# First norm of a transformer layer on eight cores: squares grouped and rooted on GpSimd, variance products moved into the first up product

**Profile.** How to read it: one execution, slowest core, us unless ns; L and a number is a source line. 1 busy time by engine, 2 the same in 40 slices (tenths; PEclk the granted TensorE clock), 3 DMA queues, 4 the chain that set the end, 5 groups by cost and what they waited for, 6 DMA issues and landing times.

```text
span 252.6 us, 5383 instructions; the slowest of 8 cores (250.5 to 252.6 us)
## 1 busy us (share of the span) xinstructions
PE 245.2 (97%) x1844; PEld 230.8 (91%) x1844; DVE 175.1 (69%) x372; ACT 108.8 (43%) x218; POOL 3.7 (1%) x15
## 2 busy tenths in 40 slices
PE   7789999999999999999999999999999999999994
PEld 7579999789999999999999999999999999998794
DVE  0089885688859977076788568877887787787722
ACT  0223320598712117812754464455446455641221
POOL 2000010000000000000000000000000000000000
PEclk9999999999999999999999999999999999999999
DMA  4899999992045999997278799999999998900002
GB/s 130 278 348 335 341 361 334 337 330 74 0 170 180 326 311 354 333 353 278 82 287 276 230 329 291 340 329 346 340 353 332 355 327 306 344 6 0 4 0 83
DMA packets 12074, 63.99 MB, mean 253 GB/s; under 512 B 1680, under 2 KB 3344, under 8 KB 4880
## 3 DMA queue, kind: packets, MB, share of 16 engines
q1 hardware_dynamic: 10512, 61.56, 71.5%
q10 hardware_dynamic: 1536, 2.10, 2.6%
HBM read 62.73 MB, written 0.52 MB: 250 GB/s over the span
## 4 chain that ended last, share of the span: by engine, by line
PE 91%; DMA 4%; SPq 2%; DVE 1%; issue 1%; ACT 0%; DVEq 0%; ACTq 0%
PE bank L672 31%; PE bank L378 7%; PE bank L606 6%; PE bank L384 6%; PE bank L371 5%; PE bank L373 5%; PE bank L372 5%; DMA slot<-lead 4%; PE bank L690 4%; PE bank L681 4%; PE bank L683 4%; PE bank L759 2%; PE bank L753 2%; PE bank L752 2%; PE bank L593 1%; SPq L333 1%
## 5 line engine op out<-in xcount | busy, mean ns | idle before, releaser
L672 PEld LDWEIGHTS bank<-hT,slot 128*128 128x128 f32 x672 | 78.4, 190 | 1.8
L672 PE MATMUL bank<-hT,slot 128*128 128x130 f32 x672 | 78.8, 275 | 0.0
L1330 DVE SCALAR_TENSOR_TENSOR conv_ab<-bank,conv,conv_ab 128x128 f32<-128x128 f32 x84 | 29.4, 349 | 16.2 <-ACT conv_ab L951 11.4
L994 DVE TENSOR_TENSOR down_lo<-slot,down_hi 128x1024 fp32r<-128x1024 f32 x22 | 26.8, 1216 | 0.1
L951 ACT ACTIVATE conv_ab<-bank,conv 128x128 f32<-128x128 f32 x42 | 19.1, 455 | 14.8 <-PE bank L672 14.7
L790 ACT ACTIVATE down_hi<-slot 128x1024 fp32r<-128x1024 f32 x22 | 23.0, 1046 | 1.2 <-DMA slot<-w_units 1.2
L790 ACT ACTIVATE part<-slot 128x512 fp32r<-128x512 f32 (+1 forms) x20 | 17.5, 877 | 9.9 <-DMA slot<-lead 9.1
L963 ACT ACTIVATE conv_ab<-conv_ab 128x128 f32<-128x128 f32 x22 | 6.8, 310 | 33.4 <-DVE conv_ab L1330 33.4
L994 DVE TENSOR_TENSOR part<-slot,part 128x512 fp32r<-128x512 f32 (+1 forms) x20 | 20.1, 1005 | 0.0
L681 PE MATMUL bank<-down_hi,g_hi 128*128 128x512 f32 x44 | 19.2, 436 | 0.0
L378 PE MATMUL bank<-slot,slot 128*128 128x130 f32 x160 | 18.0, 275 | 0.0
(11 more groups left out here) (223 smaller groups left out, 401.0 us busy)
## 6 DMA issues: line engine op xcount, KB each, us to landing
slot<-w_units SPq DMA_DIRECT2D x48, 1024.0 KB, 9.9
slot<-x_units SPq DMA_DIRECT2D x6, 1024.0 KB, 31.2
slot<-lead SPq DMA_DIRECT2D x4, 256.0 KB, 10.5
gains<-ln SPq DMA_DIRECT2D x1, 1024.0 KB, 10.5
ple_w<-w_units SPq DMA_DIRECT2D x1, 1024.0 KB, 12.7
slot<-xw ACTq DMA_DIRECT2D x3, 256.0 KB, 9.5
slot<-lead ACTq DMA_DIRECT2D x2, 256.0 KB, 10.2
slot<-lead SPq DMA_DIRECT2D x3, 128.0 KB, 3.9
```

The costliest lines, as they stand in the source:

```text
L672: last = mm(dst, w[:, part, k, :], x[:, k, :], start=k == 0, stop=k == NK - 1)
L994: return V.tensor_tensor(dst, src, hi.bitcast(fp32), ALU.subtract)
L1330: last = V.scalar_tensor_tensor(out=c, in0=u, scalar=par[:, 2 - back:3 - back], in1=c, op0=ALU.mult, op1=ALU.add)
```

**Timings so far.**

| what | value |
|---|---|
| time, median of 3 runs | 255.69 us (lowest 255.52) |
| profiled execution, its own time | 254.16 us |
| its span on the slowest core | 252.6 us (all cores 250.5 to 252.6) |
| TensorE busy | 245.2 us, 97% of the span |
| VectorE busy | 175.1 us, 69% |
| ScalarE busy | 108.8 us, 43% |
| GpSimd busy | 3.7 us, 1%, 15 instructions |
| granted TensorE clock | 0.998 to 1.000 on all cores |
| chain that ended last | TensorE 91%, DMA 4% |

**Task.**

```python
def layer_norm(x, g, b):
    mu = x.mean(-1, keepdims=True)
    var = jnp.square(x - mu).mean(-1, keepdims=True)
    return (x - mu) * lax.rsqrt(var + 1e-5) * g + b

def conv_ffn(x, w_up, conv_w, conv_b, w_down):
    u = x @ w_up                        # 1024 -> 2 * 2816
    u = causal_depthwise_conv(u, conv_w, width=3) + conv_b
    a, b = jnp.split(u, 2, axis=-1)
    return (jax.nn.gelu(a) * b) @ w_down

# h = x [1024 tokens, 1024], float32
mix = hybrid_token_mixer(h, ...)        # retention and windowed attention, output projection
h = layer_norm(ALPHA * h + mix, ln1_g, ln1_b)                # the first norm
h = layer_norm(ALPHA * h + conv_ffn(h, ...), ln2_g, ln2_b)
h = h + sigmoid(h @ w_gate) * (p @ w_ple)
```

**Patch.** The squares of each group are added up by GpSimd (two, two and one additions of 128x130) into the group's first tile, so that three variance products are left of eight. They are issued within part 0 of up product 0, before its products k = 0 and k = 6 and between k = 7's wait and its product. As they write bank 2 while part 0 of that up product runs, that part's result moves to bank 5 from bank 6. VectorE adds epsilon, GpSimd raises to the power -0.5 over 128x130, and the exp/ln pair on ScalarE and the Newton step on VectorE go.

```diff
+        def up_bank(f, part):
+            return bank(5 if (f, part) == (0, 0) else U_BANK[f % 2][part])
 # TensorE
-            for n in range(3):
-                pe.wait_ge(l_sq, n + 1)
-                for m in OUT_TILES[n]:
-                    last = mm(bank(2)[:, 0:QW], ones_ln[:, :], res_sq[:, m, :], start=m == 0, stop=m == NK - 1)
-            last.then_inc(l_var, 1)
+            def variance(n):
+                pe.wait_ge(l_pair, n + 1)
+                return mm(bank(2)[:, 0:QW], ones_ln[:, :], res_sq[:, GROUPS[n].start, :], start=n == 0, stop=n == 2)
...
                 for k in range(NK):
                     if f == 0 and part == 0:
+                        if k in (0, 6):
+                            variance(k // 6)
                         pe.wait_ge(l_hg, k // 3 + 1)
+                        if k == 7:
+                            variance(2).then_inc(l_var, 1)
 # ScalarE
-            act.wait_ge(l_var, 1)
-            rsqrt(rstd1[:, :], bank(2)[:, 0:QW], eps_ln[:, :]).then_inc(l_rstd, 1)
 # VectorE
+            dve.wait_ge(l_var, 1)
+            V.tensor_scalar(newton[:, :], bank(2)[:, 0:QW], LN_EPS, None, ALU.add).then_inc(l_eps, 1)
             dve.wait_ge(l_rstd, 1)
-            refine(rstd1[:, :], bank(2)[:, 0:QW], LN_EPS, newton[:, :])
 # GpSimd
+            for n, tiles in enumerate(GROUPS):
+                pool.wait_ge(l_sq, n + 1)
+                total = res_sq[:, tiles.start, :]
+                for m in range(tiles.start + 1, tiles.stop):
+                    if m > tiles.start + 1:
+                        pool.wait_ge(l_one, n + 1)
+                    step = G.tensor_tensor(total, total, res_sq[:, m, :], ALU.add)
+                    if m < tiles.stop - 1:
+                        step.then_inc(l_one, 1)
+                step.then_inc(l_pair, 1)
+            pool.wait_ge(l_eps, 1)
+            G.tensor_tensor(rstd1[:, :], newton[:, :], minus_half[:, :].to_broadcast([P, QW]), ALU.pow)\
+                .then_inc(l_rstd, 1)
```

More of the change, by code:

```diff
@@ L271, in build @@
                              "d_done", "d_half"))
-        ple_s, l_hg, l_h_last, u0_s = (sem(n) for n in ("ple", "l_hg", "l_h_last", "u0"))
+        ple_s, l_hg, l_h_last, u0_s, l_pair, l_one, l_eps = (
+            sem(n) for n in ("ple", "l_hg", "l_h_last", "u0", "l_pair", "l_one", "l_eps"))
         ple_done, centred_d, centred_a = sem("ple_done"), sem("centred_d"), sem("centred_a")
@@ L660, in up @@
                 rows, x = (QW + 1, hg) if f == 0 else (QW, hT)
-                dst = bank(U_BANK[f % 2][part])[:, 0:rows]
+                dst = up_bank(f, part)[:, 0:rows]
                 for k in range(NK):
                     if f == 0 and part == 0:
+                        if k in (0, 6):
+                            variance(k // 6)
                         pe.wait_ge(l_hg, k // 3 + 1)
+                        if k == 7:
+                            variance(2).then_inc(l_var, 1)
                     elif f == 1 and part == 0:
@@ L949, in conv_first @@
                 par = conv[:, f, part * 4:part * 4 + 4]
-                u = bank(U_BANK[f % 2][part]) if f else u0[:, part, :]
+                u = up_bank(f, part) if f else u0[:, part, :]
                 A(conv_ab[:, f % 2, part, :], u[:, HALO:QW], ACT.Identity,
@@ L1302, in _ @@
                 .then_inc(l_h_last, 1)
-            u = [bank(U_BANK[0][part]) for part in range(2)]
+            u = [up_bank(0, part) for part in range(2)]
             for part in range(2):
@@ L1328, in conv_taps @@
                 for back in (1, 2):
-                    u = (bank(U_BANK[f % 2][part]) if f else u0[:, part, :])[:, HALO - back:QW - back]
+                    u = (up_bank(f, part) if f else u0[:, part, :])[:, HALO - back:QW - back]
                     last = V.scalar_tensor_tensor(out=c, in0=u, scalar=par[:, 2 - back:3 - back], in1=c, op0=ALU.mult,
```

**After the run.** Change in run time: +8.6%.

| | before | after |
|---|---|---|
| time, median | 256.16 us (6 runs) | 278.28 us (6 runs) |
| ratio, 95% interval | | 1.086 (1.082 to 1.089): slower |
| profiled execution | 254.16 us, span 252.6 | 278.94 us, span 277.4 |
| GpSimd busy | 3.7 us | 27.3 us |
| granted clock, mean of a core | 0.998 to 1.000 | 0.953 to 0.963 |

The medians are over all six runs of each kernel, of which one each was in a slower state of the chip (277.71 us before, 296.74 after) that the ratio leaves out. The prediction was 258.0 us, with a range up to 263.0. The page of the kernel after shows a hole that was not there before. Columns: engine, busy tenths in 40 slices of 6.9 us.

A forecast was written before the change was run, and what follows sets the result against it. TensorE was taken to bound the kernel without slack, product stream and root chain arriving together. A power near 3 us, less 0.75, left TensorE idle 2.3 us with nothing behind to absorb it: 258.0 us, range 255.4 to 263.0.

The forecast's parts named there:

- the power's price for a column: GpSimd's root over 130 columns before up product 1: some 20 ns for each column, so the power takes near 3 us.
- two bounds from rows: Power over 130 columns: about 0.8 us if nearly free beyond one column, 60 us if one column's 0.5 us repeats.
- The sum around the term: Start of up product 1: root ready at 121.6 + X us against 122.35 before, so the power alone decides.
- X - 0.75 us: Shift of the kernel's end for a power of X us, semaphores included; TensorE idles 2.3 us before up product 1.
- The variance comes later: Root chain before up product 1: variance ends near 121.2 us instead of 120.28.
- The reason given: Late variance: GpSimd has a backlog of two additions and does one more; the third variance product stands behind seven up products.
- The saving: TensorE's product stream: five of eight variance products go, saving 1.3 us; some 0.3 us come back waiting for the first sum.
- The strongest way to the other side: Not slower: power under 0.75 us, the stream's 1 us saving counts as far as the chain allows; time 255.3 us.

**Why the prediction was wrong: the power's price for a column.**

- **Main cause, shown.** The kernel became 22 us slower because GpSimd's power over 128x130 takes 21.15 us between the variance and up product 1, the first product that needs the root; TensorE had only the last 2.0 us of up product 0 to work on behind the variance and then stood still for 21.12 us. With only the root moved to GpSimd the kernel took 277.3 us in its one execution, nearly as much as with the whole change (278.3); with the root left on ScalarE and VectorE and all else changed, 257.8; with a multiplication in place of the power, which forms no root, 256.1, where the kernel before took 255.7 in the same comparison.
- **The step that failed** is the one term that the prediction called decisive, the power's price for a column: "I take some 20 ns for each column". It measured 159 ns, so the power took 21.15 us where some 3 were put in. The prediction had two bounds from rows, 0.8 us if all columns but the first were free and 60 us if the work of the first were repeated for each (130 times its 0.5 us is 65), and put its guess close to the lower. At 20 ns the other 129 columns add 2.6 us to the 0.8, which is 3.4 us and not "near 3"; that slip is small against the miss. The runs put the power at a third of the upper bound: of the 0.55 us for one column some 0.4 are paid once, and the other 0.16 for each column. A range that ended at 263 us, with a chance of 0.28 for a power over 5.9 us, was too narrow for a term that the profile had left open from 0.8 to 60 us.
- **The sum around the term was right for the start of up product 1.** It said that the end moves by X - 0.75 us for a power of X us with its semaphores. From VectorE's result at 120.60 us to the next VectorE instruction at 142.07 X is 21.5, which makes 20.7, and up product 1 moved by 20.7 us on every core. That the two agree so closely is in part luck: such an X counts the 0.17 us from the root to VectorE's next instruction, which was there before as well, and VectorE's result came 3.33 us behind the output products where 3.2 was forecast. The forecast that TensorE idles for the X - 0.75 us alone was 0.4 us short, 21.12 against 20.7, as up product 0 was through sooner.
- **The variance comes later, right.** It was forecast at 121.2 us instead of 120.28, 0.9 us; against the output products it came 1.04 us later. The reason given, that the third variance product stands behind seven products of up product 0, held too: GpSimd's last sum was ready at 119.52 us, and TensorE came to it without a pause at 119.82. The sums by groups and three products within the up product let TensorE end up product 0 at 4.96 us behind the output products instead of 5.50, which is 0.54 us where 1.0 was forecast. From the first variance product on TensorE took 4.59 us instead of 5.67, which saves 1.1 us and not 1.3; but it began that product 0.37 us behind the end of the output products, where before the two had overlapped by 0.17, so 0.5 us came back and not 0.3. The saving did not count, as the root's chain ended last already before: with the old root and the grouped sums up product 1 started later by the same 1.04 us as the variance.
- **A rise that was not in the sum.** In the wait the granted clock fell to 0.50, and up product 1 started at that level. With the wait filled by 88 products whose result is not read the clock stayed at 1.00, and the stretch from the start of up product 1 to the residual product took 5.7 us instead of 7.6 in the mean of the cores, so the clock cost 1.9 us there. The whole kernel took 276.95 us with the fillers against 278.28, and the intervals of the two overlap. By the Trainium skill, "TensorE: Matmul & The Clock Gate", section "What's actually happening", the two levels are 1.2 and 2.4 GHz, the lower for an idle array; the trace agrees, with 0.50 and 1.00 of the granted clock.
- **The remainder is small and open.** 20.7 and 1.9 us make 22.6, near the 22.1 between the medians. In the profiled executions the stretch from the residual product to the end of the span took 123.0 to 124.0 us before and 123.0 to 125.9 after. On the slowest core after, TensorE waited 2.5 us in it for an operand of the down products that VectorE writes (`g_hi`), and ScalarE 10.8 us in all for loads; before, no core's TensorE waited over 0.6 us there. But this wait reached 1.2 us on a core with the old root and 1.3 us with the multiplication, where there was no long wait, and 1.8 us with the wait filled, where the clock didn't fall; so it isn't put down to the power's wait or to the clock. It wasn't tried apart.
- **The strongest way to the other side**, a power under 0.75 us with a time of 255.3 us, was put to the test by the multiplication, with which X is 0.72 us, 0.41 of them the instruction: up product 1 started 0.07 us earlier than before, and the time was 256.1 us against 255.7, no gain.

GpSimd's multiplication took 0.29 us over 65 columns and 0.41 over 130, 1.7 ns a column; the power's 159 ns a column are some 90 times that. The Trainium skill, "GPSIMD Engine Reference", section 3.1, states some 2.6 cycles per element for an elementwise instruction with two inputs; at its 1.2 GHz that is an estimate of 2.2 ns a column. The trace agrees roughly for the multiplication, with its 1.7 ns. At that clock the power's 159 ns are an estimate of some 190 cycles, so the price of a simple operation doesn't carry over to it.

**What to carry to other kernels.**

The power's 0.55 us over one column told little of its 21.15 us over 130: before a wide operation of a kind seen only narrow is put on the path that sets the end, measure it at two widths, and let the range reach as far as the rows leave it open. Ask which of two streams that meet ends last; taking work off the other one gained nothing here, and it cost 1 us, since it delayed the one that does. A long wait on TensorE can cost itself and then part of the work behind it at half the clock: it did so here with waits of 11 and of 21 us, and didn't with one of 1.5 us.

**What the runs showed of the hardware that was not expected.**

- GpSimd's power in float32 took 0.55 us over 1 column, 10.79 over 65 and 21.15 over 130, 0.159 to 0.160 us for each column of 128 partitions; on the same tiles a multiplication took 0.41 us over 130 columns and an addition 0.50.
- The granted clock fell to 0.50 in a wait of 21.1 us and in one of 11 us (the power over 65 columns only) alike, and cost about the same behind both: the stretch from up product 1 to the residual product, 5.7 to 5.8 us before, took 7.15 to 8.12 us behind the long wait and 7.09 to 8.44 behind the short one.
